# An expert layer whose store wait, register loads, shares and closing norm are placed anew

**Profile.** How to read it: one execution, slowest core, us unless ns; L and a number is a source line. 1 busy time by engine, 2 the same in 40 slices (tenths; PEclk the granted TensorE clock), 3 DMA queues, 4 the chain that set the end, 5 groups by cost and what they waited for, 6 DMA issues and landing times.

```text
span 1190.4 us, 26661 instructions
## 1 busy us (share of the span) xinstructions
PE 1119.3 (94%) x10688; PEld 781.6 (66%) x10688; DVE 723.3 (61%) x1518; ACT 569.2 (48%) x1037; POOL 166.7 (14%) x244
## 2 busy tenths in 40 slices
PE   6999899899999999999999967999999999999994
PEld 3666699779999999676698857453333356344452
DVE  1676756884454444777748746436756756647666
ACT  2262333346334332463343314538767777667462
POOL 8000004000000000000013000112323323222220
PEclk9998999999999999999999988979999999999997
DMA  9747494595555456344673470659999999988951
GB/s 311 273 168 273 148 305 163 181 339 178 154 165 168 158 166 206 125 152 169 185 248 108 152 248 1 247 183 366 386 358 371 349 320 374 386 294 317 330 217 40
DMA packets 172002, 276.18 MB, mean 232 GB/s; under 512 B 7717, under 2 KB 104255, under 8 KB 166760
## 3 DMA queue, kind: packets, MB, share of 16 engines
q1 hardware_dynamic: 159808, 263.62, 63.6%
q10 hardware_dynamic: 12072, 10.86, 3.2%
HBM read 268.16 MB, written 6.30 MB: 231 GB/s over the span
## 4 chain that ended last, share of the span: by engine, by line
PE 41%; DVE 4%; DMA 3%; ACT 2%; issue 1%; DVEq 0%; ACTq 0%
PE bank L1603 29%; DMA out_dram<-SD 2%; PE bank L1011 1%; PE bank L1013 1%; PE bank L1012 1%; PE bank L1562 1%; DMA XW<-in_w_exp_down_dram 1%; ACT CP L2040 1%; PE bank L1662 1%; PE bank L1663 1%; PE bank L1627 1%; PE bank L1069 1%; PE bank L1641 1%; DVE lo L2199 0%; DVE lo_raw L2423 0%
## 5 line engine op out<-in xcount | busy, mean ns | idle before, releaser
L2040 ACT COPY CP<-XW 128x512 f32 (+1 forms) x490 | 253.8, 593 | 124.9 <-PE bank L1603 104.3
L2799 DVE COPY CP<-XW 128x512 f32 (+1 forms) x490 | 208.4, 465 | 133.9 <-PE bank L1603 117.3
L999 POOL COPY CP<-XW 128x512 f32 (+1 forms) x140 | 112.4, 813 | 410.0 <-PE bank L1603 301.8
L1603 PE MATMUL bank<-CP,UG 128*32 128x512 f32 (+1 forms) x1536 | 165.1, 561 | 0.0
L2199 DVE TENSOR_TENSOR lo<-raw,hi 128x2048 fp32r<-128x2048 f32 (+1 forms) x42 | 95.8, 2281 | 86.5 <-ACT hi L1988 48.6
L1603 PEld LDWEIGHTS bank<-CP,UG 128*32 128x32 f32 x1536 | 58.0, 111 | 89.3 <-issue 67.8
L1011 PE MATMUL bank<-UH,hi 128*128 128x288 f32 x352 | 104.7, 297 | 1.6 <-DVE UL L2187 1.4
L1186 PE MATMUL bank<-UM,raw 128*128 128x288 f32 x416 | 105.9, 409 | 0.0
L1012 PE MATMUL bank<-UH,lo 128*128 128x288 f32 x352 | 103.8, 295 | 0.0
L984 POOL TENSOR_TENSOR SD<-SD,EG 128x512 f32<-128x512 f32 x16 | 24.2, 1548 | 566.3 <-PE bank L1365 566.3
L1013 PE MATMUL bank<-UL,hi 128*128 128x288 f32 x352 | 103.5, 294 | 0.0
(11 more groups left out here) (475 smaller groups left out, 2071.0 us busy)
## 6 DMA issues: line engine op xcount, KB each, us to landing
raw<-in_w_ada_dram SPq DMA_DIRECT2D x48, 1024.0 KB, 6.8
XW<-in_w_exp_down_dram SPq DMA_DIRECT2D x44, 1024.0 KB, 7.8
XW<-in_w_exp_gate_dram SPq DMA_DIRECT2D x32, 1024.0 KB, 8.5
XW<-in_w_exp_up_dram SPq DMA_DIRECT2D x32, 1024.0 KB, 8.8
raw<-in_w_in_dram SPq DMA_DIRECT2D x28, 1024.0 KB, 8.5
XW<-in_w_exp_gate_dram SPq DMA_DIRECT2D x16, 768.0 KB, 7.0
XW<-in_w_exp_up_dram SPq DMA_DIRECT2D x16, 768.0 KB, 8.1
raw<-in_w_ff_gate_dram SPq DMA_DIRECT2D x11, 1024.0 KB, 5.5
```

The lines of the kernel that those rows point to most:

```text
L999: pool.tensor_copy(weights(s_, NE + j).unsqueeze(1), XW[:, s_ % RING, bass.ds(unit[j], 1), 0:width(s_)]).then_inc(S("pool_copied"), 1)
L1603: mm = pe.matmul(to, x_[:, k_, UNIT * u:UNIT * u + UNIT], w_, start=(k_ == 0), stop=(k_ == LASTK[kind]))
L2040: act.copy(weights(s_, NE + j).unsqueeze(1), XW[:, s_ % RING, bass.ds(unit[j], 1), 0:width(s_)]).then_inc(S("act_copied"), 1)
L2799: dve.tensor_copy(weights(s_, NE + j).unsqueeze(1), XW[:, s_ % RING, bass.ds(unit[j], 1), 0:width(s_)]).then_inc(S("dve_copied"), 1)
```

**Old kernel.**

| what | value |
|---|---|
| median of 3 runs | 1191.11 us (1190.4 to 1196.7) |
| profiled execution, its own time | 1192.08 us |
| profiled execution, span | 1190.4 us |
| TensorE (PE) busy | 1119.3 us, 94% |
| VectorE (DVE) busy | 723.3 us, 61% |
| ScalarE (ACT) busy | 569.2 us, 48% |
| GpSimd (POOL) busy | 166.7 us, 14% |
| DMA | 276.18 MB, mean 232 GB/s |
| last chain, PE at L1603 (the expert steps) | 29% of the span |
| last chain, DMA out_dram<-SD (the store) | 2% of the span |

**Computes.**

```python
def moe_ffn(u, w_router, b_router, w_gate, w_up, w_down):
    logits = (u @ w_router).astype(F32) + b_router.astype(F32)
    probs = jax.nn.softmax(logits, axis=-1)
    top_p, top_i = lax.top_k(probs, TOP_K)
    top_p = top_p / jnp.sum(top_p, -1, keepdims=True)
    gates = jnp.sum(jax.nn.one_hot(top_i, N_EXPERTS, dtype=F32) * top_p[..., None], axis=-2)
    y = jnp.zeros(u.shape, F32)
    for e in range(N_EXPERTS):
        h = jax.nn.silu(u @ w_gate[e]) * (u @ w_up[e])
        y = y + gates[..., e:e + 1] * (h @ w_down[e]).astype(F32)
    return y.astype(u.dtype)
...
            f = moe_ffn(u, prm['w_router'][j], prm['b_router'][j], prm['w_exp_gate'][j],
                        prm['w_exp_up'][j], prm['w_exp_down'][j])
        x = layer_norm(DEEPNORM_ALPHA * x + (1 + g2) * f, prm['ln_g'][l, 1], prm['ln_b'][l, 1])
```

**Change tried.** The wait for the stores of SD and SP goes from ahead of the norm's scaling to ahead of the first subtraction UTL. VectorE and ScalarE load the expert numbers one by one, each just before its copy, and no longer all before the gather's first copies. The products of the shares are dropped as a job of their own: the matrix that turns OH into the masks gets six more columns (IDM), which carry the shares in a high and a low part, VectorE reads them out after each mask, and OH is widened so that the last set has full rows. TensorE spins 30 short products in place of 4 ahead of the gather. The last step walks its sets in the order 0, 1, 6, 2, 3, 4, 5; the last scatter goes tile by tile instead of set by set, and the closing norm of a tile starts as soon as that tile is summed.

```diff
@@ -100,6 +100,17 @@
     return NE // PER + j // PER
+def order(s):
+
+    return [0, 1, 6, 2, 3, 4, 5] if s == NX - 1 else list(range(SETS))
+
+
+def set_done(s, t):
+
+
+    return SETS * s + order(s).index(t) + 1
+
+
 def copied(js, s, t):
@@ -107,7 +118,6 @@
 AT7 = {(2, t): ('mask', t) for t in range(SETS)}
-AT7[3, 0] = ('share',)
 for _c in range(len(WIDTH)):
     for _t, _at in enumerate(((1, 0), (1, 2), (1, 4), (1, 6), (2, 1), (2, 3), (2, 5))):
         AT7[2 * KT * (_c + 1) + _at[0], _at[1]] = ('turn', _c, _t)
@@ -715,9 +725,9 @@
         GT = nc.alloc_sbuf_tensor_at("GT", [P, 2, 512], F32, offset=uh_at + 4 * 3 * D)
         UTH = at_m("UTH", 0, [TT, NTT, D], F32R)
         UTL = at_m("UTL", NTT * D, [TT, NTT, D], F32R)
-        OH = at_m("OH", 2 * NTT * D, [TT, NTT, NSLOT], F32R)
+        OH = at_m("OH", 2 * NTT * D, [TT, NTT, NSLOT + P - UNIT], F32R)
         HX = at_m("HX", 0, [P, XT, NSLOT])
-        o = XT * NSLOT
+        o = max(XT * NSLOT, 2 * NTT * D + NTT * (NSLOT + P - UNIT))
         CPU = at_m("CPU", o, [P, 512]); o += 512
         UG = at_m("UG", o, [P, KT, NSLOT])
         YH = at_m("YH", o, [P, SETS, 512], F32R)
...
@@ -1545,7 +1558,7 @@
                         if v == 0:
                             pe.wait_ge(S("uth_made"), 1)
                             pe.wait_ge(S("utl_made"), 1)
-                            spin(0, 0, 4)
+                            spin(0, 0, 30)
                             pe.wait_ge(S("uth_made"), 3)
                             pe.wait_ge(S("onehot_made"), 1)
                         elif v == KT:
@@ -1606,27 +1619,13 @@
                     def mask(t):
+                        if t == 0:
+                            pe.wait_ge(S("share_made"), 1)
+                        else:
+                            pe.wait_ge(S("share_read"), t)
                         for c in range(NTT):
-                            if t < SETS - 1:
-                                mm = pe.transpose(bank[7][:, c * TT:c * TT + TT], OH[:, c, t * P:t * P + P].bitcast(F32), ident[0:TT, 0:TT])
-                                continue
-                            for q in range(PER):
-                                mm = pe.matmul(bank[7][UNIT * q:UNIT * q + UNIT, c * TT:c * TT + TT],
-                                               OH[:, c, t * P:t * P + UNIT].bitcast(F32), ident[0:TT, 0:TT], start=True, stop=True)
-                        return mm
-
-                    def share():
-
-
-                        pe.wait_ge(S("share_made"), 1)
-                        for t in range(SETS):
-                            for q in range(1 if t < SETS - 1 else PER):
-                                rows, at_ = (slice(0, P), slice(t * P, t * P + P)) if t < SETS - 1 else \
-                                    (slice(UNIT * q, UNIT * q + UNIT), slice(t * P, t * P + UNIT))
-                                for c in range(NTT):
-                                    pe.matmul(bank[7][rows, 4 * t:4 * t + 3], OH[:, c, at_].bitcast(F32), M2[:, c, :],
-                                              start=(c == 0), stop=(c == NTT - 1))
-                                mm = pe.matmul(bank[7][rows, 4 * t + 3:4 * t + 4], IOTA[0:1, at_], ones[0:1, 0:1], start=True, stop=True)
+                            mm = pe.matmul(bank[7][:, c * (TT + 6):c * (TT + 6) + TT + 6], OH[:, c, t * P:t * P + P], IDM[:, c, :],
+                                           start=True, stop=True)
                         return mm
                     def turn_h(c, t):
@@ -1656,29 +1655,29 @@
                             mm = pe.matmul(bank[7][0:(P, NS)[x], j * P:j * P + P], who, ident[:, :], start=True, stop=True)
                         return mm
-                    def scatter(b, c, t):
+                    def scatter(b, c, t, ts):
                         v = slice(c * P, c * P + ROWS[c])
-                        pe.matmul(bank[b][0:ROWS[c], :], ST[:, t, v], YH[:, t, :], start=(t == 0), stop=False)
-                        return pe.matmul(bank[b][0:ROWS[c], :], ST[:, t, v], YL[:, t, :], start=False, stop=(t == SETS - 1))
+                        pe.matmul(bank[b][0:ROWS[c], :], ST[:, t, v], YH[:, t, :], start=(t == ts[0]), stop=False)
+                        return pe.matmul(bank[b][0:ROWS[c], :], ST[:, t, v], YL[:, t, :], start=False, stop=(t == ts[-1]))
                     def out(c):
                         pe.wait_ge(S("yl_made"), SETS)
                         for t in range(SETS):
-                            mm = scatter(7, c, t)
+                            mm = scatter(7, c, t, range(SETS))
                         return mm
                     for s_ in range(NX):
-                        for t in range(SETS):
+                        for t in order(s_):
                             unit_set(s_, t)
                             if (s_, t) in AT7:
                                 what, *of = AT7[s_, t]
                                 pe.wait_ge(read[7], base[7] + IN7.index(AT7[s_, t]))
+                                if AT7[s_, t] == ('turn', 0, 0):
+                                    pe.wait_ge(S("share_read"), SETS)
                                 if what == 'mask':
                                     mm = mask(*of)
-                                elif what == 'share':
-                                    mm = share()
                                 elif what == 'turn':
                                     mm = turn_h(*of)
                                 elif what == 'rest':
@@ -1689,12 +1688,12 @@
                                     mm = out(*of)
                                 mm.then_inc(full[7], 1)
                     pe.wait_ge(read[7], base[7] + len(IN7))
-                    for t in range(SETS):
-                        pe.wait_ge(S("yl_made"), SETS + max(t, 1) + 1)
-                        for c in range(3):
-                            mm = scatter((7, 0, 1)[c], c, t)
-                            if t == SETS - 1:
-                                mm.then_inc(S("y_full"), 1)
+                    for c in range(3):
+                        for x, t in enumerate(order(NX - 1)):
+                            if c == 0:
+                                pe.wait_ge(S("yl_made"), SETS + x + 1)
+                            mm = scatter((7, 0, 1)[c], c, t, order(NX - 1))
+                        mm.then_inc(S("y_full"), 1)
             walk(step)
@@ -2044,14 +2043,13 @@
                         act.wait_ge(S("ug_full"), v + 1)
                         c0, c1 = UG_CUT[v // KT], UG_CUT[v // KT + 1]
                         act.copy(UG[:, v % KT, c0:c1], bank[v % 6][:, 0:c1 - c0]).then_inc(S("ug_read_act"), 1)
-                        if v == 0:
+                        if v == 2:
                             act.wait_ge(S("units_known"), 1)
-                            for j in ACT_COPIES:
-                                unit[j] = act.value_load(XID[0:1, j:j + 1], min_val=0, max_val=NE - 1)
                             x_loaded(act, 0, 0)
                             x_loaded(act, 0, 1)
-                        if v // 2 < len(ACT_COPIES):
-                            copy(0, ACT_COPIES[v // 2])
+                        for j in ACT_COPIES[v // 2 - 1:v // 2] if v else ():
+                            unit[j] = act.value_load(XID[0:1, j:j + 1], min_val=0, max_val=NE - 1)
+                            copy(0, j)
                     def read7(what):
@@ -2060,22 +2058,23 @@
                     for s_ in range(NX):
                         kind, c, k_ = XS[s_]
                         w_ = width(s_)
-                        for t in range(SETS):
+                        for t in order(s_):
                             if k_ == LASTK[kind] and kind == 'gate':
-                                act.wait_ge(S("x_set"), SETS * s_ + t + 1)
+                                act.wait_ge(S("x_set"), set_done(s_, t))
                                 dst, src = (SGX[:, t, 0:w_], bank[t][:, 0:w_]) if t < SETS - 1 else \
                                     (SGU[0:w_ // PER, :], bank[t][0:w_ // PER, 0:P])
                                 act.activation(dst, src, ACT.Silu).then_inc(S("gate_read"), 1)
                             elif k_ == LASTK[kind] and kind == 'down':
                                 if t < SETS - 1:
-                                    act.wait_ge(S("x_set"), SETS * s_ + t + 1)
+                                    act.wait_ge(S("x_set"), set_done(s_, t))
+                                    act.wait_ge(S("gsl_made"), 1)
                                     act.activation(YH[:, t, :], bank[t][:, :], ACT.Copy, scale=GSL[:, t:t + 1]).then_inc(S("yh_made"), 1)
                                 else:
                                     act.wait_ge(S("spread"), c + 1)
                                     act.activation(YH[:, t, :], ZT[:, :], ACT.Copy).then_inc(S("yh_made"), 1)
                             js = [j for j in ACT_COPIES if set_of(j) == t]
                             if js and s_ + 1 < NX:
```

(93 more changed lines are left out.)

**Effect.** New time over old: 0.9721, so faster.

The changed kernel takes 1159.46 us (median of four runs, 1155.04 to 1163.48) against 1191.45 us before (median of four runs, 1190.40 to 1196.70). The ratio is 0.9721, with a 95% interval of 0.9682 to 0.9759: 32 us faster. The profiled execution's own time is 1159.57 us, its span 1157.6 us.

The account below looks back on a forecast made before the run. A serial chain was taken to bound first, then the expert weights' stream with DMA and TensorE nearly level, then VectorE's closing norm. Savings of 10.8 + 5 + 9 + 7, about 32 us, gave 1159 us; range 1150 to 1171 us.

Parts of the forecast that it names:

- The store's wait: Before the second norm's scaling: moved to the first UTL subtraction, the wait should cost nothing, saving 10.8 us.
- The register loads: In the gather, before VectorE's first UG copy: loading one by one lets TensorE's banks empty, saving 5 us (3 to 8).
- The shares: Stretch from 772 to 785 us: masks take over the shares' products; the stream gets back 13 us less 4, about 9.
- the limit: Expert weight stream after the shares: claimed to be at its limit, as shown by a 12.44 us wait for down weights.
- masks that wait for ScalarE and VectorE: At the masks that take over the shares: each must wait for both engines, perhaps 2 us in all.
- The closing norm: At the end on VectorE: first sums some 7 us earlier, two tiles' norms overlapping TensorE; 7 us saved.
- the weight stream takes back what the store's wait had cost: Rival at the expert weights: they eat gains as a longer wait; with the wait put back, under 6 us rise.
- worst case of 1205 us: Late store, longer weight wait, masks costing 21 us against 7 won at the end; held unlikely, slower given 0.02.

**Why the time fell, and which steps of the prediction held.**

The main cause is four pieces of one serial chain, from the second layer's norm to the end, each shortened in its own stage, with nothing of it taken back behind. With one part at a time put back the kernel took 8.9 us more (the wait for the store), 4.1 (the register loads), 13.3 (the shares' job) and 4.1 (the closing norm), 30.4 us together, where the whole change brought 32. By the stages of the traces the four are 12.2, 6.1, 13.6 and 5.9 us; the 4.1 us of the loads and of the norm are within the spread of the runs and rest on these stages. The forecast of 1159 us meets the measured 1159.46 us, but two of its four terms were mis-sized, in opposite directions.

**The store's wait, forecast 10.8 us: held.** VectorE stood 10.80 us before the norm's scaling for a 2 MB store that took 22.0 us to land, among weight loads (331 GB/s in all at that time). Moved some 12 us further down, the wait costs nothing: the store landed at 708.1 us, and the operation that now waits for it started at 709.95 us, held by VectorE's own work. The forecast had said a margin of 2.8 us; it was 1.8 us. With the wait put back the stand was 10.76 us, and the selection behind it also took 1.4 us longer. The forecast had left that out: TensorE, which stood as well (10.2 us before the change), came out of the pause at a granted clock of 0.58 for the next 6.0 us, where the changed kernel shows 1.00. The page DMA: Bandwidth & Descriptors of the Trainium skill says (in "Issuing engines are not separate DMA queues") that transfers issued from different engines end up interleaved on the same 16 DMA engines; the trace agrees in that this store, issued by ScalarE, took 22.0 us beside SyncE's loads.

**The register loads, forecast 5 us, between 3 and 8: held.** VectorE and ScalarE each loaded all their expert numbers into registers before their next copy. VectorE's eight loads kept it from its first copy out of PSUM for 5.81 us; ScalarE stood 8.53 us, some 4.4 of them until VectorE had made the numbers and 4.2 while it loaded its seven. TensorE ran out of banks in the middle of the gather. With the loads put back in one piece TensorE stood 3.55 us and then ran 6.9 us at a granted clock of 0.52, about the lower level of 1.2 GHz: a group of three products took 1.20 us where it took 0.70 at the full clock. The gather lasted 24.33 us, in the changed kernel 18.38. The page TensorE: Matmul & The Clock Gate of the Trainium skill (Part 1, on the clock gate) says that the throttled level is the default and activity lifts it; for this pause the trace agrees, since the products behind it are the slow ones.

**The 30 short products ahead of the gather: left out of the sum, and rightly free.** They end 2.5 us after the first one-hot rows, and so delay the gather; but the gather then runs at the full clock from its first product. With 4 of them it started 2.4 us earlier after the selection and lasted 2.5 us longer. So the change's gain in the gather comes from the loads, not from the short products.

**The shares, forecast 9 us: the step failed, and the gain was 13.6 us in the trace.** The forecast took the weight stream to be at its limit, and gave it back the 13 us of the shares' job less 4 us for the bytes that moved meanwhile. Two things in that were wrong.

The first is the limit. It was read from a piece of 12.44 us in the chain before, taken for a wait for down weights. The piece is the transfer's way from issue to landing; ScalarE, the engine that went on behind it, stood 1.25 us for it, and TensorE was busy 10.90 of the 12.00 us. TensorE set the pace from the job on: before the change it was busy 77.00 of the 77.00 us behind the job and 89.64 of the next 90.00, and in the changed kernel 62.40 of 62.40 and 89.45 of 89.80. So TensorE hardly stood for weights there, and what it no longer does is saved whole, without the 4 us of deduction. The stream kept up because it had been held by the job too: the queue that issues the loads stood 13.0 us for a buffer that TensorE still held, and the stream ran at 129 GB/s in the job and at 166 GB/s for 13.1 us behind it, where it otherwise moves 376. That is a loss of about 13 us against the changed kernel (an estimate: 15.8 us from these rates, less 2.8 us for the changed kernel's own 13.8 us at 300 GB/s).

The second is that the job's cost didn't end with it. With only the shares put back, the clock stood at 1.00 in the job's first 2.1 us, at 0.53 in the other 9.5 us, and still at 0.54 in the 5.1 us of expert products behind, about the lower level of 1.2 GHz. The job's 11.6 us and some 2.3 us lost behind it (an estimate, from 5.1 us at 0.54) make up most of the 14.6 us by which the weights land later. Against this stands what the forecast had put at 2 us outside its sum: masks that wait for ScalarE and VectorE take 9.96 us in place of 8.90, 1.06 us more.

**The closing norm, forecast 7 us: the step failed, and the gain was 5.0 us.** That the first sum comes earlier was right, but by less than the 7 us forecast: it comes 3.53 us after the last expert step, and 9.10 us with the old end put back, 5.57 us. The norms of the first two tiles, which the forecast saw overlap TensorE, save nothing: VectorE works through all three tiles without a pause in either form, 14.32 us in the old order and 14.84 us in the new. The pieces of 1.17 us marked "issue" in the chain before, which look like gaps, are covered by an operation of VectorE in its timeline.

**The rivals.** That the weight stream takes back what the store's wait had cost is refuted: with that wait put back, the stages from the gather to the last expert step were those of the changed kernel to within 0.6 us. The forecast's worst case of 1205 us needed the store to land later by the time won, and 3 us for each mask; the store took 22.4 us in place of 22.0, and the masks cost 1.06 us in all.

**Why the total came out right.** From before to after, the shares gave 4.5 us more than forecast and the end 2.0 less; the loads, with the later start of the gather counted in, gave 0.3 us more, the stand 0.5 less, and the selection 1.2 us that were not forecast. The forecast of 32 us is thus below the 35.3 us that the stages lost. The profiled execution showed 32.8 us, since it came 2.4 us later to the norm, in a part that the change doesn't touch: that point lay between 691.1 and 699.8 us in seven traces. So the last 3 us of the agreement are chance, and that the two wrong terms offset each other in part was luck too.

**What to carry to other kernels.**

Ask of a small job on the pacing engine not only how long it runs, but which buffers it holds meanwhile and at what clock the engine comes out of it. Here the ring stood still with the job, so the load stream lost about as much as TensorE, and both got it back when the job went. Read a DMA piece of the chain as the time from issue to landing: the store's piece was 22.03 us where VectorE stood 10.80, and the down weights' 12.44 us where ScalarE stood 1.25. Where an engine's closing work has no pause, as VectorE's here, starting it earlier pays by the earlier start alone, and a new order inside it pays nothing. A long wait for a store can often be moved behind work that doesn't touch the stored memory: compare the landing time with the time at which the new place would be reached, and with what that place gains from the other parts.

**What the runs showed of the hardware that was not expected.**

TensorE lost its clock while the profile showed it busy all the time. In the shares' job it shows 12.90 us of work in 12.90 us, in products of 3 columns and of 1; the granted clock was 1.00 for the first 2.1 us and 0.53 for the other 9.5. A round of six products took 0.83 us at the start and 1.44 us later. The clock stayed at 0.54 over the next 5.1 us of ordinary expert products and was 1.00 behind them. So here a full busy share in the profile was no sign of a full clock.

Eight numbers loaded into registers in one piece show as 5.81 us of issue on VectorE, 0.73 us each, and seven on ScalarE, from the moment the numbers were there, took 4.2 us, 0.59 us each. A single load just ahead of the copy that uses it shows as 0.45 us the first time; of the seven later ones, two show as 0.16 and 0.17 us, and ahead of the other five the profile names no issue.
